# A gated delta rule on one core: the triangular inverse applied inside the scan instead of ahead of it

## The diff under test

- WK and UV are gone. In each slot the residual `rest = beta*v - beta*exp(G)*(k S)` is made first (product z with the raw keys `ks`, then one VectorE operation), then multiplied by TT of the tile (product v), and ScalarE copies the result from PSUM to `u`. So the scan has one more product per tile (for tile 0 the product of TT with `bv` alone), and one more trip out of PSUM on the way from one state to the next.
- A slot takes eight projection steps instead of six, in three portions instead of two; the last pass takes four. The other 24 steps stand behind QK, X, T_O, TX and T_V alone; between QK's steps and X's there is none, so C, Z1, Z2, ZI and X follow one another directly. T_V moves behind TX.
- The squares of the output rows go from one VectorE operation and one reduction to a ScalarE `Square` with accumulation in each slot. The scaling of the keys by VectorE goes; ScalarE copies the keys to `ks`.
- The value taps and the third `low` half of the weights go from the stages, and from GpSimd, to VectorE inside the slots or behind QK. The query projection of the attention part moves from the last pass to the one before it.

```diff
...
+    by_vector = [w for h in range(-1, HA - 1) for w in range(first_job[h] + 1, first_job[h + 1])]
...
-    A2 = ("QK", "C", "Z1", "Z2", "ZI", "X", "T_O", "T_V", "TX", "WK", "UV")
-    SHARE = {"QK": 4, "C": 5, "Z1": 5, "Z2": 5, "ZI": 4, "T_O": 3, "X": 4, "T_V": 3, "TX": 4, "WK": 3, "UV": 3}
+    A2 = ("QK", "C", "Z1", "Z2", "ZI", "X", "T_O", "TX", "T_V")
+    SHARE = {"QK": 4, "X": 6, "T_O": 4, "TX": 4, "T_V": 6}
+    LAST_SHARE = {"QK": 5, "X": 4, "T_O": 2, "T_V": 1}
...
-        per = 6 if h < 0 else 4 if h == HA - 2 else 6
+        per = 4 if h == HA - 1 else 6 if h in (-1, HA - 2) else 8
...
-        return (hi - lo + 1) // 2, (hi - lo) // 2
+        return (hi - lo + 2) // 3, (hi - lo) // 3, (hi - lo + 1) // 3
...
@@ scalar, each slot
+                        if h >= 0:
+                            act.wait_ge(s["v"], NCHUNK * h + n + 1)
+                            act.activation(u[:, n % 2, :], sw[:, 2 * P:3 * P], ACT.Copy).then_inc(s["u"], 1)
                         next(part, None)
...
-                            act.activation(obuf[0:r, n, :], ob[(NCHUNK * h + n) % 2][0:r, 0:P], ACT.Copy).then_inc(s["o_taken"], 1)
+                            act.activation(obuf[0:r, n, :], out[0:r, 0:P], ACT.Copy)
...
+                            act.activation(out[0:r, P:2 * P], out[0:r, 0:P], ACT.Square, accum_out=ssq[0:r, 0, n:n + 1]).then_inc(s["o_taken"], 1)
...
@@ tensor, stages
-                    if name == "WK":
-                        pe.wait_ge(s["kb"], a + 1)
-                        evacuated(pe, a, "TX")
-                        stage(a, "WK", mul(kt, TT))
-                    if name == "UV":
-                        evacuated(pe, a, "T_V")
-                        stage(a, "UV", mul(TT, bv))
...
@@ tensor, slot n > 0
-                        pe.matmul(sw[:, 0:P], WE[:, n, 0:P], Sn, start=True, stop=True).then_inc(s["ws"], 1)
-                        pe.wait_ge(s["o_taken"], NCHUNK * h + n + 1)
-                        pe.matmul(out[:, 0:P], WE[:, n, P:2 * P], Sn, start=True, stop=False)
-                        run(fill, before)
-                        pe.wait_ge(s["u"], (NCHUNK - 1) * h + n)
-                        pe.matmul(sw[:, P:2 * P], tl(kd, n), u[:, n % 2, :], start=True, stop=True).then_inc(s["ds"], 1)
-                        pe.matmul(out[:, 0:P], tl(PT, n), u[:, n % 2, :], start=False, stop=True).then_inc(s["o"], 1)
-                        run(fill, behind)
+                            pe.matmul(sw[:, 0:P], tl(ks, n), Sn, start=True, stop=True).then_inc(s["z"], 1)
+                            pe.wait_ge(s["o_taken"], NCHUNK * h + n + 1)
+                            pe.matmul(out[:, 0:P], tl(qd, n), Sn, start=True, stop=False)
+                            run(fill, fills[0])
+                            pe.wait_ge(s["rest"], (NCHUNK - 1) * h + n)
+                            pe.matmul(sw[:, 2 * P:3 * P], tl(TT, n), rest[:, :], start=True, stop=True).then_inc(s["v"], 1)
+                            run(fill, fills[1])
+                        pe.wait_ge(s["u"], NCHUNK * h + n + 1)
+                        pe.matmul(sw[:, P:2 * P], tl(kd, n), u[:, n % 2, :], start=True, stop=True).then_inc(s["ds"], 1)
...
+                        pe.matmul(out[:, 0:P], tl(PT, n), u[:, n % 2, :], start=(n == 0), stop=True).then_inc(s["o"], 1)
+                        run(fill, fills[2])
...
@@ vector, slot n > 0
-                        dve.tensor_tensor(u[:, n % 2, :], tl(UV, n), sw[:, 0:P], ALU.subtract).then_inc(s["u"], 1)
+                        dve.scalar_tensor_tensor(out=rest[:, :], in0=sw[:, 0:P], scalar=nbeg[:, h % 2, n:n + 1], in1=tl(bv, n),
+                                                 op0=ALU.mult, op1=ALU.add).then_inc(s["rest"], 1)
...
@@ vector, stages
-                        st.link(dve.tensor_tensor(by_tile(yat), obuf[:, :, :], obuf[:, :, :], ALU.mult))
-                        st.link(dve.tensor_reduce(ssq[:, 0, :], by_tile(yat), AX.X, ALU.add))
-                            dve.tensor_tensor(by_tile(kt), by_tile(kt), col[:, 2, :].unsqueeze(2).to_broadcast([P, TILES, P]),
-                                              ALU.mult).then_inc(s["kb"], 1)
...
```

More of the change, by code:

```diff
@@ L65 @@
 V_ORDER, V_THR, V_CHUNK, V_PAIR = 16, 20, 32, 72
-Q_G, Q_CUM, Q_NBETA, Q_BETA, Q_BEG, Q_KD, Q_GL0, Q_GL1 = range(8)
+Q_G, Q_CUM, Q_NBETA, Q_BETA, Q_NBEG, Q_KD, Q_GL0, Q_GL1 = range(8)
 NQ = 8
@@ L550, in phase_deltanet @@
         jobs += [(h + 2, b) for b in (KB, QB, VB) if h + 2 < HA]
-        jobs += [(HA, b) for b in ((KB,) if h == HA - 2 else (QB, VB) if h == HA - 1 else ())]
+        jobs += [(HA, b) for b in ((KB, QB) if h == HA - 2 else (VB,) if h == HA - 1 else ())]
     first_job[HA] = len(jobs)
@@ L585, in stage_steps @@
         left = start(h + 1) - start(h) - after_slots(h)
-        upto = [sum(SHARE[name] for name in A2[:n]) for n in (i, i + 1, len(A2))]
+        share = SHARE if h < HA - 1 else LAST_SHARE
+        upto = [sum(share.get(name, 0) for name in A2[:n]) for n in (i, i + 1, len(A2))]
         return left * upto[1] // upto[2] - left * upto[0] // upto[2]
@@ L615, in phase_deltanet @@
         yat = buf("yat", [P, PAD])
-        Dm, EG, ET, C, TT, kt, kd, PT, UV = (buf(n, [P, PAD]) for n in
-                                             ("Dm", "EG", "ET", "C", "TT", "kt", "kd", "PT", "UV"))
+        Dm, EG, ET, C, TT, kt, kd, PT, bv = (buf(n, [P, PAD]) for n in
+                                             ("Dm", "EG", "ET", "C", "TT", "kt", "kd", "PT", "bv"))
         RT, R = (buf(n, [P, TILES * HB2]) for n in ("RT", "R"))
         HALVES = (slice(0, HB2), slice(HB2, P))
-        WE = buf("WE", [P, TILES, 2 * P])
-        we = WE[:, :, :].rearrange("p t c -> p (t c)")
+        qd, ks = buf("qd", [P, PAD]), buf("ks", [P, PAD])
         WZ = TILES * HB2
         NB, CR = C[:, 0:WZ], C[:, WZ:2 * WZ]
-        Z1, Z2, XL = we[:, 0:WZ], we[:, WZ:2 * WZ], we[:, 2 * WZ:3 * WZ]
-        IV, bv, sqq = UV[:, 0:WZ], ET, kt
+        Z1, Z2, XL = qd[:, 0:WZ], qd[:, WZ:2 * WZ], NB
+        IV, sqq = bv[:, 0:WZ], kt
         blk = buf("blk", [P, BS, BS])
@@ L638, in phase_deltanet @@
         u = buf("u", [P, 2, P])
+        rest = buf("rest", [P, P])
+        nbeg = buf("nbeg", [P, 2, TILES])
         c1 = buf("c1", [P, BS])
@@ L649, in phase_deltanet @@
             "actv", "sq", "rows_in", "eg_in", "dm_min", "dm", "cols", "rk", "blk_in", "x_raw", "x_off", "x_in",
-            "x_one", "x_done", "rt", "r", "kd", "kb", "eq", "st_in", "S_out", "y_out", "tail_out",
-            "ws", "u", "ds", "S", "o", "o_taken", "ms", "rms", "on", "chain",
+            "x_one", "x_done", "rt", "r", "kd", "ks", "eq", "st_in", "S_out", "y_out", "tail_out",
+            "z", "rest", "v", "u", "ds", "S", "o", "o_taken", "ms", "rms", "on", "chain",
             "nt", "y_in", "y_act", "g_made", "cum", "e_in", "e_done", "gcol", "growT", "grow", "grow_out")}
@@ L835, in prep @@
                     yield
-                    yield
                     for g in range(NGRP):
@@ L849, in prep @@
                     x.then_inc(s["r"], 1)
[L851 to L854, removed]
                 def evacuate_upper(a, stage, dst):
@@ L893, in _ @@
                             act.wait_ge(s["o"], NCHUNK * h + n + 1)
-                            act.activation(obuf[0:r, n, :], ob[(NCHUNK * h + n) % 2][0:r, 0:P], ACT.Copy).then_inc(s["o_taken"], 1)
+                            out = ob[(NCHUNK * h + n) % 2]
+                            act.activation(obuf[0:r, n, :], out[0:r, 0:P], ACT.Copy)
+                            if n == 0:
+                                act.wait_ge(s["ms"], h)
+                            act.activation(out[0:r, P:2 * P], out[0:r, 0:P], ACT.Square, accum_out=ssq[0:r, 0, n:n + 1]).then_inc(s["o_taken"], 1)
                         now = done + sum(slot_steps(h, n))
@@ L904, in _ @@
                         if a < HA:
-                            if stage == "X":
+                            if stage == "QK":
                                 silu(a, VB)
@@ L908, in _ @@
                                 evacuate_upper(a, "TX", lambda g: grp3(TT, g)[HALVES[0], :, HB2:P])
[L909 to L915, removed]
+                            if stage == "X":
+                                act.wait_ge(s["actv"], 3 * a + 1)
+                                if a > 0:
+                                    act.wait_ge(s["ds"], NCHUNK * a)
+                                act.activation(ks[:, :], f[KB][:, :], ACT.Copy).then_inc(s["ks"], 1)
                             if stage == "T_V" and a + 1 < HA:
+                                act.wait_ge(s["ks"], a + 1)
                                 tap(a + 1, KB)
-                        if h >= 0 and stage == "ZI":
+                        if h >= 0 and stage == "C":
                             act.wait_ge(s["ms"], h + 1)
@@ L1006, in cross @@
                     up, low = HALVES
-                    return corner(tl(ET, t)[up, low], hl(IV, 0, t), out, 1)
```

(156 more changed lines are left out.)

59 lines of the change are left out of this document (2 added, 57 removed).

## The computation

```python
def gated_delta_rule(q, k, v, g, beta, s0):      # T in chunks of L
    G = jnp.cumsum(gc, axis=-1)
    decay_in = jnp.exp(jnp.where(causal, G[..., :, None] - G[..., None, :], -jnp.inf))
    kk = jnp.einsum('nbhid,nbhjd->nbhij', kc, kc)
    M = jnp.where(strict, bc[..., :, None] * kk * decay_in, 0.0)
    rhs = jnp.concatenate([bc[..., None] * vc, (bc * jnp.exp(G))[..., None] * kc], axis=-1)
    sol = lax.linalg.triangular_solve(M + eye, rhs, left_side=True, lower=True)
    u_v, w_k = sol[..., :DV], sol[..., DV:]
    qk = jnp.einsum('nbhid,nbhjd->nbhij', qc, kc) * decay_in
    q_dec = qc * jnp.exp(G)[..., None]
    k_dec = kc * jnp.exp(G[..., -1:] - G)[..., None]

    def step(S, xs):
        u = u_v_n - jnp.einsum('bhld,bhdv->bhlv', w_k_n, S)
        o = jnp.einsum('bhld,bhdv->bhlv', q_dec_n, S) + jnp.einsum('bhij,bhjv->bhiv', qk_n, u)
        S = S * g_last_n[..., None, None] + jnp.einsum('bhld,bhlv->bhdv', k_dec_n, u)
        return S, o
...
    o = o * lax.rsqrt(jnp.mean(o * o, -1, keepdims=True) + RMS_EPS) * norm_w   # per row, then gated by silu(z)
```

## Where the time went without the edit

| | |
|---|---|
| median time | 1744.43 us |
| profiled execution, span | 1743.5 us |
| PE busy | 1638.5 us (94%) |
| DVE busy | 1099.3 us (63%) |
| ACT busy | 729.1 us (42%) |
| 200 to 600 us, TensorE | busy 400.0 us of 400.0, granted clock 1.00 |
| 200 to 600 us, VectorE | busy 313.9 us |
| 200 to 600 us, ScalarE | busy 210.5 us |
| first product of slot 0, first to last head | 142.8 us to 663.1 us |
| ScalarE, one table load | 1283 ns |

### Its profile

The page is one execution under the profiler, slowest core; times in us unless marked ns, Lnnn a source line. Parts: engine busy times, 40 slices in busy tenths (PEclk is TensorE's granted clock), DMA queues, the critical chain, the costliest instruction groups (busy, mean ns, idle before and its releaser), DMA issues. The chain is left out here.

```text
span 1743.5 us, 30855 instructions
## 1 busy us (share of the span) xinstructions
PE 1638.5 (94%) x11642; PEld 1418.0 (81%) x11643; DVE 1099.3 (63%) x2286; ACT 729.1 (42%) x1376; POOL 165.4 (9%) x160
## 2 busy tenths in 40 slices
PE   5999999999999999999998999999999989999990
PEld 3899999999999989778874799999987855666650
DVE  6587787878778782666546221035349866777756
ACT  5656454554545442445444332122121114444434
POOL 0100000000000001000000000000000004344430
PEclk9999999999999999999999999999999989999995
DMA  9211202021120201523409321123323359988866
GB/s 368 75 48 54 77 18 81 25 82 41 54 81 17 79 16 55 203 91 134 154 1 326 125 80 55 43 72 107 121 91 102 143 219 354 323 274 264 262 164 218
DMA packets 68194, 222.11 MB, mean 127 GB/s; under 512 B 10812, under 2 KB 16724, under 8 KB 62436
## 3 DMA queue, kind: packets, MB, share of 16 engines
q1 hardware_dynamic: 57892, 183.41, 29.1%
q0 software_dynamic: 10176, 36.97, 8.0%
HBM read 180.50 MB, written 42.48 MB: 128 GB/s over the span
## 5 line engine op out<-in xcount | busy, mean ns | idle before, releaser
L145 PE MATMUL banks<-hT_high,w_high 128*128 128x352 f32 x840 | 294.6, 351 | 2.9 <-ACT raw L778 2.0
L147 PE MATMUL banks<-hT_high,w_low 128*128 128x352 f32 x840 | 272.0, 324 | 0.0
L146 PE MATMUL banks<-hT_low,w_high 128*128 128x352 f32 x840 | 271.8, 324 | 0.0
L145 PEld LDWEIGHTS banks<-hT_high,w_high 128*128 128x128 f32 x840 | 159.6, 190 | 10.6 <-issue 3.3
L146 PEld LDWEIGHTS banks<-hT_low,w_high 128*128 128x128 f32 x840 | 160.1, 191 | 0.0
L147 PEld LDWEIGHTS banks<-hT_high,w_low 128*128 128x128 f32 x840 | 159.1, 189 | 0.0
L1146 DVE SCALAR_TENSOR_TENSOR f<-raw,cw,f 128x1059 f32<-128x1059 f32 x72 | 96.7, 1344 | 36.0 <-ACT UV L854 35.7
L145 PE MATMUL pg<-hT_high,w_high 128*128 128x352 f32 x360 | 116.2, 323 | 0.8 <-PEq L1500 0.8
L146 PE MATMUL pg<-hT_low,w_high 128*128 128x352 f32 x360 | 115.4, 320 | 0.0
L147 PE MATMUL pg<-hT_high,w_low 128*128 128x352 f32 x360 | 115.3, 320 | 0.0
L2874 PE MATMUL psD<-wdn,aTx 128*128 x192 | 87.0, 596 | 2.3 <-DVE ob L3006 1.6
(11 more groups left out here) (485 smaller groups left out, 4043.6 us busy)
## 6 DMA issues: line engine op xcount, KB each, us to landing
wgu<-in_w_gu SPq DMA_DIRECT2D x16, 2048.0 KB, 8.1
wraw<-in_w_gdn SPq DMA_DIRECT2D x32, 512.0 KB, 3.6
wdn<-in_w_dn SPq DMA_DIRECT2D x16, 1024.0 KB, 12.9
spare<-in_w_mod SPq DMA_DIRECT2D x15, 512.0 KB, 8.2
wm<-in_w_mod SPq DMA_DIRECT2D x6, 1024.0 KB, 13.3
Dm<-tmp_g_rows SPq DMA_DIRECT2D x8, 576.0 KB, 5.5
EG<-tmp_g_rows SPq DMA_DIRECT2D x8, 576.0 KB, 6.5
tmp_ya<-yat SPq DMA_DIRECT2D x8, 528.0 KB, 2.8
```

The lines of the kernel that those rows point to most:

```text
L145: pe.matmul(out, lh, rh, start=start, stop=False)
L146: pe.matmul(out, lh, rl, start=False, stop=False)
L147: return pe.matmul(out, ll, rh, start=False, stop=stop)
```

## On the chip

Faster: a run takes 1.1% less time than it did.

The changed kernel took 1725.38 us (median of four runs, 1722.93 to 1728.97); the kernel before, 1744.16 us (1743.74 to 1745.52). The ratio is 0.9892, 95% interval 0.9878 to 0.9906: 18.8 us faster. The prediction of 1736 us had the direction; the range of 1727 to 1748 us ended 1.6 us above the measured median.

The account below looks back on a forecast made before the run. TensorE, with no idle time from 200 to 600 us, was taken as the bound in the delta rule passes. Products saved 16.3 us and losses cost 8 us: 1744.4 - 16.3 + 8 = 1736 us, range 1727 to 1748 us.

Parts of the forecast that it names:

- The main cause: Delta rule passes: eighteen TensorE products per head removed, nine added in slots, 2.04 us less per head, 16.3 us over eight.
- the loss of 8 us: All eight heads: inverse stages without steps, output scaling and slots waiting for ScalarE cost 1 us a head in all.
- I take 0.5 us a head: Stages C to X without projection steps, plus output scaling VectorE must finish ahead of T_O: 0.5 us lost per head.
- ScalarE late in two slots of each head: Slots awaiting ScalarE's copy of about 0.27 us: two per head pass 4.97 us, costing 0.5 to 1 us.
- should mostly keep up: VectorE in the passes: loses 4 us of work per pass, gains one subtraction, so it should mostly keep up.
- The rival: ScalarE 0.8 us late in four or more slots per head: 26 us back, near 1754 us; slower by over 0.2%: 0.18.

## Afterwards

### Why the prediction had the direction right and the gain too small

**The main cause was named rightly and sized nearly rightly; what was set against it was wrong.** The kernel became 18.8 us faster because its bound, TensorE, got nine products a head fewer, 8 x 1.98 = 15.8 us, and because five stages of the inverse now follow one another without projection steps between, 8 x 0.75 = 6.0 us. Waits in the last slot of a pass and at the end of the phase took some of it back.

TensorE is the bound in the passes of the delta rule, and the change takes nine products of 128x128 f32 a head off it: two blocks of 2.01 us each (the inverse applied to keys and to values, nine products each) go, nine products in the slots at 0.22 to 0.23 us come. That is 1.98 us a pass by the trace; the prediction had 2.04 us a head, 16.3 us in all. Issuing the new product twice made a pass 1.85 us longer and the kernel about 12.5 us slower, which shows that such products are paid in full there. The Trainium skill ("FP8 and Floating Point Precision", TensorE Precision Notes) counts four passes of the array for true FP32. For 128 columns at 2.4 GHz that is an estimate of 4 x 128 / 2.4 = 213 ns, and the trace's 222 ns is 4% above it.

**The step that failed is the loss of 8 us that was set against it.** In its place the runs showed a further gain of 6.0 us in the passes, and losses only in the last slot of a pass (0.4 us) and at the end of the phase. The loss had three terms.

1. *"I take 0.5 us a head" for the products of the inverse without projection steps between them.* The sign was wrong. The five stages cost TensorE 7.99 us in five blocks before, and 7.24 us in one block after. With one step put back behind each of four stages a pass grew by 0.77 us (73.2 to 74.0) and the kernel took 1730.4 us against 1725.4. The prediction compared VectorE's 1.1 us for a group with TensorE's 1.26 us for a stage, which is right, and found little to wait for; it then charged 0.5 us anyway, for this and for the scaling of the output ahead of its transposes, and left out what a break costs. The scaling cost nothing: the block of the transposes behind it took 1.25 us before and after. Stage C alone between projection steps cost 1.39 us, and 1.11 us from its start to that of Z1 when Z1 followed directly: 0.28 us for that break, and 1.1 us for four if each costs the same. About a third of that was then given back by waits, the longest 0.50 us for VectorE within X.

2. *ScalarE late in two slots of each head, 0.5 to 1 us.* This did not happen in passes 0 to 5. There the copy to `u` started 0.31 us after its product in every slot, and ended 0.48 us or more before TensorE's product with it (0.32 us before the load of its weights). A second copy of 0.27 us put ahead of it left these passes at 73.2 to 73.3 us. The fullest slot shows how the count went wrong (timeline of ScalarE, changed kernel, from one copy to `u` to the next):

```profile
363.79 0.28 ACT L884 ACTIVATE u<-banks 128x128 f32<-128x128 f32 x1 [2.58 <-PE banks L1115]
364.08 1.28 ACT L802 ACT_TABLE_LOAD   x1
365.38 1.06 ACT L802 ACTIVATE f<-f 128x1024 f32<-128x1024 f32 x1
...
366.46 0.26 ACT L892 ACTIVATE obuf<-banks 128x128 f32<-128x128 f32 x1
...
367.50 1.08 ACT L760 ACTIVATE w_high<-wraw 128x1024 fp32r<-128x1024 f32 x1
368.74 0.28 ACT L884 ACTIVATE u<-banks 128x128 f32<-128x128 f32 x1 [0.16 <-PE banks L1115]
```

   A table load, a SiLU, the output copy, the square, five small copies of a projection's last third and the high half of the weights all fall into this slot, and still 0.16 us of 4.95 us are idle. From the first copy to `u` to the start of the next, ScalarE's recorded times add up to 5.8 us; by such a sum the slot of 4.97 us goes over. Small operations overlap their neighbours: the five copies of that last third are recorded with 0.17 to 0.46 us each, 1.19 us in all, and the next instruction starts 0.60 us after the first of them. No slot went over, where the prediction counted two.

3. *VectorE "should mostly keep up".* It did: besides the 0.50 us within X, the one wait left in passes 0 to 5 is that of the last slot, 0.4 us, where the state waits behind two transposes of 2.23 and 0.48 us. That it keeps up is the work of the rest of the change. Closing the stages up in the kernel before, with VectorE's taps, square and reduction still among them, made the block of the inverse 12.97 us instead of 7.99 and the kernel 46 us slower. And with six steps a slot instead of eight the changed kernel took 1751.2 us, more than the kernel before.

**What the prediction left out: the end of the phase.** It counted eight equal heads, but the last two passes also exchange a projection, the query projection of attention: pass 6 now has six projection steps a slot for four, pass 7 four for six. Taking the moved matmuls at 0.16 us each, pass 6 became 7.3 us shorter, more than the 2.55 us of the passes ahead of it. The kernel before had waited in it, and the granted clock fell to 0.50 (1.2 GHz) there, where the changed kernel kept 1.00 in this pass (timeline of TensorE, then a window with the columns busy us of PE, PEld, DVE, ACT, POOL, granted clock, DMA share, GB/s behind its length):

```profile
633.68 2.00 PE L990 MATMUL banks<-R,C 64*64 64x64 f32 x36 [2.08 <-issue]
635.61 0.66 PE L145 MATMUL banks<-hT_high,w_high 128*128 128x352 f32 x1
...
634.00:637.30 3.30, 3.30 (x39) 3.18 (x35) 2.30 (x4) 0.00 (x0) 0.00 (x0) 0.50 0.02 5
```

Pass 7 became 5.1 us longer, 2.0 us of it for its nine new products. In it TensorE takes up the copy to `u` 0.05 us after its end in nearly every slot, so there the copy sets the pace; a second copy made this pass 1.5 us longer. And attention starts 2.95 us later behind the last projection than before. Of that 1.9 us stand ahead of attention's first transposes, a wait of 2.85 us where it was 0.91 us (timelines of TensorE; the first fence is the kernel before, the second the one after):

```profile
707.42 0.52 PE L1744 MATMUL psy<-consts,raw 128*128 128x128 f32 x3 [0.91 <-PEq L698]
```

```profile
686.47 0.52 PE L1741 MATMUL psy<-consts,raw 128*128 128x128 f32 x3 [2.85 <-PEq L698]
687.56 0.90 PE L1741 MATMUL psy<-consts,raw 128*128 128x128 f32 x3 [0.58 <-ACT v L1636]
```

The other 1.0 us goes with the clock: from 687.5 to 694.2 us it was 0.50, where the kernel before had 1.00 in the same work, and the second three transposes took 0.90 us instead of 0.55. What makes the wait wasn't tried, and the moved projection was not tried by itself.

**The rival** of the prediction, ScalarE late in four or more slots of each head and 1754 us, fell with term 2. It is not far off in another arrangement: six steps in each slot, with nothing else changed, gave 1751.2 us, there mostly through VectorE, a transfer and the weights; TensorE's waits for the copy to `u` were some 0.3 us of 4.6 us in the pass.

### What to carry to other kernels

Where one engine shows no idle time in a stretch, a change that takes work off it is worth that work, and a loss set against it has to be found in a named slot: look up the fullest slot of each other engine and compare it with the slot's length before charging anything, by start times and not by a sum of recorded times, which here came to 5.8 us for work that fitted into 4.95 us. Longer ways from engine to engine cost nothing while the filling between them is longer than they are; here eight steps a slot covered them and six or four did not. Filling between dependent products isn't free either: where the evacuating engine has nothing else to do in that stretch, leave the filling out, and first move its other work elsewhere.

### What the runs showed of the hardware that I had not expected

- Breaking a run of 64x64 f32 products with projection matmuls cost 0.28 us a break (1.39 us alone against 1.11 us in a run). Breaking runs of 128x128 f32 products cost next to nothing: a lone product between projection matmuls took 0.227 us, one more in a run 0.222 us. The runs do not show why the small ones differ.
- With the stages closed up in the kernel before, TensorE waited some 5 us in the block of the inverse of a pass. There the granted clock of the pass fell to 0.98, and the pass grew by more than the waits. With six steps a slot in the changed kernel the waits came to 4.6 us as well, but spread over the pass, and the clock of that pass stayed at 1.00, though in one pass of that run it was 0.98. In passes 0 to 5 of the changed kernel, with waits of at most 0.7 us, it stayed at 1.00.
